# Expert tokens gathered and combined by one-hot products on chip, 64 slots per expert, experts in order of count

**Profile.** The page is one execution under the profiler, slowest core; times in us unless marked ns, Lnnn a source line. Parts: engine busy times, 40 slices in busy tenths (PEclk is TensorE's granted clock), DMA queues, the critical chain, the costliest instruction groups (busy, mean ns, idle before and its releaser), DMA issues.

```text
span 1391.1 us, 39777 instructions
## 1 busy us (share of the span) xinstructions
PE 1289.3 (93%) x17288; PEld 713.9 (51%) x17288; DVE 466.5 (34%) x893; ACT 267.5 (19%) x602; POOL 195.0 (14%) x281
## 2 busy tenths in 40 slices
PE   4898999975999999999999999999999999999970
PEld 1796566762444454444555444445555554455540
DVE  0112455446223323323223323323223323323226
ACT  1124444123111111111111111111111111111102
POOL 2205120601000000011000000010000000110003
PEclk9898999985999999999999999999999999999995
DMA  9955487126999999999999999999999999999966
GB/s 334 380 189 180 168 275 239 50 91 259 361 421 420 419 420 419 420 419 418 419 420 419 420 420 420 419 420 417 419 420 420 419 420 419 420 420 418 418 257 226
DMA packets 91310, 498.35 MB, mean 358 GB/s; under 512 B 11876, under 2 KB 15092, under 8 KB 41280
## 3 DMA queue, kind: packets, MB, share of 16 engines
q1 hardware_dynamic: 69552, 437.98, 77.3%
q0 software_dynamic: 13328, 39.04, 7.9%
q10 hardware_dynamic: 8400, 20.93, 4.0%
HBM read 475.57 MB, written 23.25 MB: 359 GB/s over the span
## 4 chain that ended last, share of the span: by engine, by line
PE 85%; DMA 5%; DVE 4%; issue 1%; ACT 1%; SPq 1%; POOL 0%; DVEq 0%; ACTq 0%; POOLq 0%
PE ps L1770 45%; PE ps L1783 15%; PE ps L1788 7%; PE ps L1482 4%; DMA ring<-in_moe_w 4%; PE ps L1695 3%; PE ps L1444 2%; PE ps L1651 1%; PE ps L1427 1%; PE ps L1579 1%; SPq L497 1%; PE ps L1522 1%; DVE y_got L1382 1%; DMA hm<-in_uq_w 1%; PE ps L1757 1%
## 5 line engine op out<-in xcount | busy, mean ns | idle before, releaser
L1770 PE MATMUL ps<-ring,xT 128*32 128x256 f32 x9216 | 507.4, 380 | 4.6 <-DVE xT L1307 3.9
L1770 PEld LDWEIGHTS ps<-ring,xT 128*32 128x32 f32 x9216 | 298.1, 110 | 222.6 <-issue 29.3
L1783 PE MATMUL ps<-y_got,aT 128*32 128x512 f32 x2048 | 243.3, 592 | 0.0
L1335 DVE TENSOR_TENSOR raw<-ps,bias_row 128x768 f32<-128x768 f32 x64 | 61.3, 958 | 471.5 <-PE ps L1770 471.5
L1770 PE MATMUL ps<-y_got,xT 128*32 128x256 f32 x3072 | 171.6, 379 | 0.0
L920 ACT ACTIVATE sig<-glu 128x384 f32<-128x384 f32 x64 | 33.6, 525 | 575.3 <-DVE glu L1338 575.3
L1770 PEld LDWEIGHTS ps<-y_got,xT 128*32 128x32 f32 x3072 | 100.3, 110 | 65.4
L1788 PE MATMUL ps<-y_got,aT 128*32 128x512 f32 x1024 | 133.4, 592 | 0.0
L1783 PEld LDWEIGHTS ps<-y_got,aT 128*32 128x32 f32 x2048 | 66.1, 110 | 120.2 <-issue 113.3
L646 POOL COPY cur_idx<-slot_tok 128x3 int32 x32 | 5.9, 185 | 836.2 <-DVE xT L1307 836.2
L650 POOL DMA_INDIRECT x_slots<-h_rows,cur_idx x96 | 92.0, 959 | 45.9 <-POOL cur_idx L646 25.0
(11 more groups left out here) (270 smaller groups left out, 923.9 us busy)
## 6 DMA issues: line engine op xcount, KB each, us to landing
ring<-in_moe_w SPq DMA_DIRECT2D x192, 1024.0 KB, 18.9
y_got<-in_moe_w SPq DMA_DIRECT2D x192, 1024.0 KB, 20.0
ring<-in_ada_w SPq DMA_DIRECT2D x24, 1024.0 KB, 7.2
y_rows<-y_blk ACTq DMA_DIRECT2D x32, 384.0 KB, 7.1
ring<-in_in_w SPq DMA_DIRECT2D x6, 960.0 KB, 13.6
y_rows<-qabs POOLq DMA_DIRECT2D x15, 384.0 KB, 12.7
latT<-in_cache_lat_t POOLq DMA_DIRECT2D x8, 512.0 KB, 3.9
lat<-in_cache_lat POOLq DMA_DIRECT2D x8, 512.0 KB, 3.8
```

The source lines that it names most:

```text
L1335: nc.vector.tensor_tensor(raw[:, f], gate_up(f), bias_row[:, f, :].unsqueeze(1).to_broadcast([P, NSUB, 2 * P]), ALU.add).then_inc(S["gu_em ...
L1770: ins = nc.tensor.matmul(out.rearrange("p (a n) -> p a n", a=8), xT[:, g, 2 * j + k, :], w[:, k, :, q, :], start=(j == 0 and k == 0), stop ...
L1783: nc.tensor.matmul(main[q * SUB:(q + 1) * SUB, :], a_of(kt0 + k, g), w[:, k, c, :], start=(first and k == 0), stop=(last and k == 1))
```

**Timings so far.**

| | before |
|---|---|
| time, median of 3 runs | 1392.42 us (1390.86 to 1392.72) |
| span of the profiled execution (its own time) | 1391.1 us |
| TensorE (PE) busy | 1289.3 us, 93% |
| VectorE (DVE) busy | 466.5 us, 34% |
| ScalarE (ACT) busy | 267.5 us, 19% |
| GpSimd (POOL) busy | 195.0 us, 14% |
| bytes moved | 498.35 MB, mean 358 GB/s |
| chain that ended last | PE 85%, DMA 5%, DVE 4% |

**Task.**

```python
def clamped_swiglu(gu):
    glu = jnp.minimum(gu[..., :D_FF], SWIGLU_LIMIT)
    lin = jnp.clip(gu[..., D_FF:], -SWIGLU_LIMIT, SWIGLU_LIMIT)
    return glu * jax.nn.sigmoid(SWIGLU_ALPHA * glu) * (lin + 1)

def moe_ffn(h, w_router, b_router, w_gate_up, b_gate_up, w_down, b_down):
    logits = (h @ w_router + b_router).astype(jnp.float32)
    top_val, top_idx = lax.top_k(logits, TOP_K)
    gate = jax.nn.softmax(top_val, axis=-1)
...
    def expert_block(args):
        tok, e = args
        gu = h[tok] @ w_gate_up[e] + b_gate_up[e]
        return clamped_swiglu(gu) @ w_down[e] + b_down[e]
...
    y = y * slot_w[:, None].astype(y.dtype)
    return jnp.zeros_like(h).at[slot_tok].add(y)
```

**Modification.** Token rows no longer pass through memory. For each block VectorE builds one-hot matrices from a token's position within an expert: TensorE multiplies them with the kept rows `h` to gather a block's slots into PSUM (`gather`), and multiplies gate-weighted, transposed ones with the block's output to add it to every token (`combine`), which VectorE adds to `acc`. Gate-up biases are accumulated in PSUM by TensorE. A block has 64 slots; at four fixed places in the loop stand the four experts with the highest counts, with 96 slots; the first and last places are held by experts 0 and 31. An expert with more tokens than its place holds gets further blocks after the loop. Weights are addressed by the computed order; the first block's units are requested before the router, the second ring lying in memory that attention has left. The cores of the diff:

```diff
-ROW = D // 4
 MAIN = 64
 CAP = 96
-NOVF = NT * P * TOPK // (CAP + 1)
+NSUB = 3
+BIG_AT = (5, 12, 19, 26)
+N_BIG = len(BIG_AT)
+NOVF = NT * P * TOPK // (MAIN + 1)
 NBLK = NE + NOVF + 1
-MID_TOKEN = NT * P // 2
-MID_SLOT = (CAP - 1) / 2
-ROUNDER = 1.5 * 2.0 ** 23
+N_OVER = -(-(NT * P - MAIN) // MAIN)
+FIRST, LAST = 0, NE - 1
 
...
+    key = NE - 1 - e
+    key[FIRST], key[LAST] = 1e6, -1e6
+    rank_at = np.zeros(NE, np.float32)
+    rank_at[list(BIG_AT)] = 1 + np.arange(N_BIG)
+    small = [p for p in range(1, NE - 1) if p not in BIG_AT]
+    rank_at[small] = 1 + N_BIG + np.arange(len(small))
+    rank_at[NE - 1] = NE - 1
+    c["expert_id"] = np.tile(np.stack([key, rank_at, e, MAIN * e])[None], (P, 1, 1))
     c["row_expert"] = np.tile((np.arange(96) % 32).astype(np.float32)[:, None], (1, P))
...
+    GU, XG, YB, GT, MORE, AT = (6, 7), 0, 5, 3, (4, 1), 4
+    Z = ((1, 2), (3, 4), (1, 2))
+
+    def gate_up(f, g):
+
+        return ps[:, GU[f], g * 256:(g + 1) * 256] if g < 2 else ps[:, MORE[f], 0:256]
+
+    def z_pair(t):
+
+        return ps[:, Z[t][0]:Z[t][1] + 1, :].rearrange("p a b -> p (a b)")
+
+    def fori_runs():
+
+        first = 1
+        for n, p in enumerate(BIG_AT):
+            yield first, p, n
+            first = p + 1
+        yield first, NE - 1, None
...
+        for j in range(MOE_UNITS):
+            if j in (2, 3, 4, 5):
+                continue
+            if j < 2:
+                used_up(sp, units[N_PRE - SLOTS + j])
+            else:
+                filled(sp, "oS")
+            nc.sync.dma_start(moe_place(j), moe_w[FIRST, j]).then_inc(moe_sem(j), 16)
+        for j in range(2, SLOTS):
             used_up(sp, units[N_PRE - SLOTS + j])
...
+            nc.sync.dma_start(moe_place(j), moe_w[FIRST, j]).then_inc(moe_sem(j), 16)
+        sp.wait_ge(S["order_ready"], 1)
         with sp.Fori(1, NE) as i:
-            stream(i, i)
-        sp.wait_ge(S["table_ready"], 1)
-        n_ovf = sp.value_load(ovf_table[0:1, NOVF:NOVF + 1], min_val=0, max_val=NOVF)
+            expert = sp.value_load(order_table[0:1, bass.ds(i, 1)], min_val=0, max_val=NE - 1)
+            stream(i, expert)
...
+        def rows_out(i):
+
+            a.wait_ge(S["unit_used"], moe_used(i, MOE_UNITS - 1))
+            nc.scalar.copy(y_blk[:, :], ps[:, YB, :]).then_inc(S["y_copied"], 1)
+
+        def more_rows_out(n):
+
+            nc.scalar.copy(y_more[:, :], ps[:, XG, :]).then_inc(S["more_copied"], 1)
+
...
+        step(nc.vector.scalar_tensor_tensor(picked[:, :, :], ranks, 1.0, chosen[:, :, :], ALU.add, ALU.mult))
+        for t in range(NT):
+            last = nc.vector.tensor_scalar(token_of[:, t, :], slot_ids[:, 0, 0:CAP], picked[:, t, FIRST:FIRST + 1], None, ALU.is_equal)
+        last.then_inc(S["first_ready"], 1)
...
+        step(nc.vector.scalar_tensor_tensor(key, counted, float(NE), expert_ids[:, 0, :], ALU.mult, ALU.add))
+        step(nc.vector.tensor_tensor(key_above[:, :, :], key.unsqueeze(1).to_broadcast([P, NE, NE]),
+                                     key.unsqueeze(2).to_broadcast([P, NE, NE]), ALU.is_gt))
+        step(nc.vector.tensor_reduce(rank, key_above[:, :, :], AX, ALU.add))
+        step(nc.vector.tensor_tensor(col, rank, fold[:, :], ALU.mult))
+        step(nc.vector.tensor_reduce(rank_col, col, AX, ALU.add))
+        step(nc.vector.tensor_scalar(hot_e[:, 0:NE], expert_ids[0:NE, 1, :], rank_col[0:NE], None, ALU.is_equal))
+        nc.vector.tensor_scalar(known[:, 0:NE], hot_e[:, 0:NE], own_id, None, ALU.mult).then_inc(S["order_hot"], 1)
...
+        def turn_x(i):
+
+            v.wait_ge(S["gathered"], i + 1)
+            nc.vector.transpose(xT[:, 0:2].rearrange("p g k c -> p (g k c)"), ps[:, XG, :]).then_inc(S["xT_ready"], 1)
...
+        def prepare(i):
+
+            v.wait_ge(S["slots_turned"], i)
+            for t in range(NT):
+                nc.vector.tensor_scalar(token_of[:, t, :], slot_ids[:, 0, 0:CAP], pos_at[:, t, bass.ds(i, 1)], None, ALU.is_equal)
+            nc.vector.tensor_scalar(sel_e[:, :], row_expert[:, 0:SUB], block_expert[0:96, bass.ds(i, 1)], None, ALU.is_equal)
+            for t in range(NT):
+                last = nc.vector.tensor_scalar(gate_of[:, t, :], slot_ids[:, 1, :], pos_at[:, t, bass.ds(i, 1)],
+                                               gate_at[:, t, bass.ds(i, 1)], ALU.is_equal, ALU.mult)
+            last.then_inc(S["block_ready"], 1)
...
+        def add_rows(i):
+
+            for t in range(NT):
+                v.wait_ge(S["z_done"], i * NT + t + 1)
+                nc.vector.tensor_tensor(acc[:, t, :], acc[:, t, :], z_pair(t), ALU.add).then_inc(S["z_added"], 1)
+
+        def expert_block(i):
+            half(i, 0)
+            half(i, 1)
+            prepare(i + 1)
+            turn_x(i + 1)
+            add_rows(i)
...
+        def big_block(i, n):
+            v.wait_ge(S["more_gathered"], n + 1)
+            nc.vector.transpose(xT[:, 2].rearrange("p k c -> p (k c)"), ps[:, XG, 0:256]).then_inc(S["more_xT_ready"], 1)
+            for t in range(NT):
+                last = nc.vector.tensor_scalar(gate_more[:, t, :], slot_ids[:, 2, :], pos_at[:, t, i:i + 1], gate_at[:, t, i:i + 1],
+                                               ALU.is_equal, ALU.mult)
+            last.then_inc(S["more_gates"], 1)
+            for f in range(2):
+                half(i, f)
+                swiglu(n, f, "more_")
+            prepare(i + 1)
+            turn_x(i + 1)
+            add_rows(i)
...
+        def add_gated(i):
+
+            for t in range(NT):
+                v.wait_ge(S["z_done"], i * NT + t + 1)
+                nc.vector.tensor_tensor(acc[:, t, :], z_pair(t), gate_f[:, t // 2, :], ALU.mult).then_inc(S["z_added"], 1)
+                v.wait_ge(S["z_added"], i * NT + t + 1)
+                nc.vector.tensor_tensor(x[:, t, :], x[:, t, :], acc[:, t, :], ALU.add).then_inc(S["x_added"], 1)
...
+        def bias_products(groups):
+
+            for f in range(2):
+                for g in groups:
+                    for q in range(4):
+                        nc.tensor.matmul(gate_up(f, g)[q * SUB:(q + 1) * SUB, :], sel_e[:, :], bias_gu[:, f, q, :],
+                                         start=(g != 1), stop=False, skip_group_check=True)
+
+        def gather(groups, out):
+
+            for n, g in enumerate(groups):
+                for t in range(NT):
+                    cols = h[:, t, :].rearrange("n (k q c) -> n q k c", k=KT, q=4)
+                    for q in range(4):
+                        dst = out[q * SUB:(q + 1) * SUB, n * 256:(n + 1) * 256].rearrange("p (k c) -> p k c", k=KT)
+                        ins = nc.tensor.matmul(dst, token_of[:, t, g * SUB:(g + 1) * SUB], cols[:, q], start=(t == 0),
+                                               stop=(t == NT - 1))
+            return ins
+
+        def turn_gates(src):
+
             for t in range(NT):
-                ins = nc.tensor.matmul(out[t * NE:(t + 1) * NE, 0:P], hot_gate[:, t * TOPK + k, :], ident[:, :], start=(k == 0),
-                                       stop=(k == TOPK - 1))
...
+        def gate_up_products(i, n, groups=(0, 1)):
+
             f, j = n // 4, n % 4
             w = moe_place(n).rearrange("p (k a q n) -> p k a q n", k=2, a=8, q=4)
             for k in range(2):
-                for g in range(NSUB):
+                for g in groups:
                     for q in range(4):
-                        out = gate_up(f)[q * SUB:(q + 1) * SUB, g, :]
+                        out = gate_up(f, g)[q * SUB:(q + 1) * SUB, :]
                         ins = nc.tensor.matmul(out.rearrange("p (a n) -> p a n", a=8), xT[:, g, 2 * j + k, :], w[:, k, :, q, :],
-                                               start=(j == 0 and k == 0), stop=(j == 3 and k == 1))
-            ins.then_inc(S["unit_used"], 1)
-
...
+        def down_products(n, out):
+
             w = moe_place(n).rearrange("p (k c n) -> p k c n", k=2, c=2)
             kt0 = 2 * (n % 4)
             for k in range(2):
                 for c in range(2):
                     for g in range(2):
                         q = 2 * c + g
-                        nc.tensor.matmul(main[q * SUB:(q + 1) * SUB, :], a_of(kt0 + k, g),
-                                         w[:, k, c, :], start=(first and k == 0), stop=(last and k == 1))
-            for k in range(2):
+                        ins = nc.tensor.matmul(out[q * SUB:(q + 1) * SUB, :], a_of(kt0 + k, g), w[:, k, c, :],
+                                               start=(n == 8 and k == 0), stop=(n == 11 and k == 1))
...
+        def combine(i, more=False):
+
+            for t in range(NT):
+                if t == 2:
+                    pe.wait_ge(S["z_added"], i * NT + 1)
                 for c in range(2):
...
+                    r = slice(64 * c, 64 * c + 64)
+                    out = ps[:, Z[t][c], :]
+                    ins = nc.tensor.matmul(out, gate_slots[r, t * P:(t + 1) * P], y_blk[r, :], start=True, stop=not more)
+                if more:
```

(234 more changed lines are left out.)

528 lines of the change are left out of this document (202 added, 326 removed).

**Predicted.** In the expert loop TensorE and the transfers at 420 GB/s were both taken as full. From 1392 us, gains of 13 us at the start, 17 in the loop and 24 at the end gave 1338 us, range 1306 to 1374.

**After the run.** Change in run time: -3.8%.

The kernel after takes 1339.34 us (median; 1336.52 to 1340.41), the kernel before 1392.43 us: a ratio of 0.9619, 95% interval 0.9606 to 0.9631.

What follows compares the result with a forecast made beforehand.

Steps and rivals of the forecast that it cites:

- The price of a block: Expert loop: an ordinary block sums to 26.7 us on TensorE plus 1.9 us of waiting, 28.6 us; with 96 slots 44 us.
- the loop: Expert loop: 40 + 27 x 28.6 + 4 x 44 = 988 us instead of 1005, a gain of 17 us.
- the end: Behind the loop: store, gather and weighting of rows, 40 us, become about 17 us; 24 us gained.
- the start: Ahead of the loop: 22.4 us from `chosen` to the first product become about 9, a gain of 13 us.
- The combine: In each block: 12 instructions of 512 columns take 2.6 us if the two row halves run side by side.
- The wait for VectorE: End of each block: three additions over 1024 columns must empty the banks before the next block's transposes; 1.9 us added.
- The floor of a block is 30.0 us: Expert loop, also after the change: a block's 12.58 MB of weights at 420 GB/s need 30.0 us.
- The other side: If two experts hold more than 64 tokens outside the large places, each costs another block, about 32 us; time about 1402 us.

**Why the prediction was right, and where its terms were off.**

**The outcome.** 1338 us was predicted, 1339.34 us measured. The price of a block and what sets it were right; that the total came within 1.4 us is partly luck, as the loop gained 5.0 us more than forecast, and the end 5.1 us and the start 1.4 us less. The cause of the loop's part, 22 of 52.5 us, is that one change lowered two limits at once. In the kernel before, TensorE's products filled 31.24 us of a block and the transfers about 31.9 us. Halving the weight bytes alone saved 2.7 us, leaving out the products of the third slot group alone 4.4 us, both together 301.8 us (one run). The change takes the token rows off the transfers, 39 MB with the zeros written into their buffer, which leaves 30.0 us of weights per block, and takes TensorE to 28.79 us in a 64-slot block. By these runs either half alone would have met the other limit. The remaining 30.5 us lie outside the loop: 11.6 us ahead of it, 18.9 us behind it; there the traces show the transfers of token rows and the tables for them gone, but no run took these parts apart.

**The price of a block: right as a sum.** The forecast added up the products by durations from the trace and a wait for VectorE.

| | forecast | measured |
|---|---|---|
| gate-up of a 64-slot block | 13.7 | 13.83 |
| down | 6.9 | 6.87 |
| gather | 2.6 | 2.70 |
| combine, biases, transposes and the wait | 2.6 + 0.9 + 1.9 | 5.39 |
| 64-slot block | 28.6 | 28.79 |
| 96-slot block | 44 | 43.8 |
| first block | 40 | 38.4 |

The combine was priced on the condition that its two halves of 64 rows run side by side: its first eight products took 1.99 us, where one after the other would need eight steps of 0.43 us, 3.4 us (a step as in the down products: 64 in 6.87 us, four side by side). The Trainium skill, "TensorEngine Tiling (Array Packing)", section "Tiling Modes", lists two independent tiles of 64x128; the trace agrees.

The wait for VectorE is real: with the additions cut to half the columns a block took 27.72 us instead of 28.79 us and the kernel 1308.83 us. Its size was missed. It was put at 1.9 us ahead of the next block's transposes; the trace shows TensorE idle for 0.47 us ahead of the third token group's products and for 0.78 us ahead of the transposes, 1.25 us in all. The combine, the biases and the transposes themselves take the other 4.1 us, where 3.5 us were forecast. The two misses cancel, so that 5.4 us came out right by luck. An addition of 1024 columns takes 1.22 us and one of 512 columns 0.69 us, so halving it saves less than half. The Trainium skill, "VectorE: DVE Perf Modes", section "The TRN2 errata", gives (N + 151) / 0.96 ns for a float32 addition of N columns, 1.22 and 0.69 us; the trace agrees with both, here with one operand in PSUM.

**"The floor of a block is 30.0 us": too strong.** The 64-slot blocks run at 28.79 us, below the time of their weights, and TensorE never waits for a transfer. The floor holds for the average. By these figures the transfers fall behind by 6 x 1.2 = 7.2 us over the six 64-slot blocks between two large places, the twelve-unit ring holds 30 us, and a large block of 43.8 us fills it again (the DMA share drops to 0.91 there). The sum did not suffer, because it took the block times from TensorE. That TensorE and not the stream sets the loop after is shown by four more 96-slot places: 60.0 us more in the trace, 15.0 us each, with nothing given back. There is little room below: six small blocks and a large one take 216.5 us, and with the additions halved they took 210.1 us, 30.0 us a block, which is the time of their weights, still without a wait for a transfer.

The transfers ran at 419 to 423 GB/s for hundreds of us, in a kernel that runs on one core. The Trainium skill, "DMA: Bandwidth & Descriptors", section "Where 436 GB/s comes from", names about 358 GB/s per core as what binds transfers from memory; the same page, in its section "Bandwidth", gives that figure for two cores of a pair that stream at once, and 425 GB/s for 16 MB with one. The trace agrees with the latter. By 358 GB/s a block's weights would need, as an estimate, 12.58 MB / 358 GB/s = 35.1 us; the measurement decides.

**The start: its size was right, its end moved.** From the choice of experts to the first product 22.4 us were to become 9; they became 8.2. But the choice itself came 2.6 us later than before. The delay is 1.3 us at the first projection product (44.27 against 42.94 us) and 3.0 us at the query projection, which waits for a weight transfer that took 8.8 us instead of 7.6 us. The longer transfer goes with the change: it took 8.7 to 9.1 us in all three traces taken with the start of the kernel after, and 7.5 to 7.6 us in all four with that of the kernel before. Why is not shown. The moment of the choice itself varies between runs of the same start, from 318.7 to 321.0 us with the old one and from 320.9 to 324.8 us with the new one, so the 2.6 us are not a fixed price. So 11.6 us were gained instead of 13.

**The end: mis-sized.** 24 us of gain were forecast, 18.9 us came. The stretch behind the last down product, counted to the end of the last norm product, was to fall from 40 to 17 us, which is 23 and not 24 us; counted so, it fell from 39.6 to 20.8 us (to the end of the span from 42.7 to 23.8 us). The 17 us were not added up from terms, so which was missed cannot be said exactly, but the trace shows two delays. VectorE first has the earlier sums to add to `x` and is not free for the combine's result until 1318.68 us, about 2 us after the first group's combine is done. And the final norms of the three token groups follow one another, 3.6 us each from 1327.03 to 1334.22 us, because ScalarE squares the next group only behind the store of the one before; the kernel before ran the first two between the weightings of the rows.

**The loop: off in the other direction.** 17 us of gain were forecast, 22.0 us came. The sum counted the gather and combine of all 32 blocks in the loop; the last block has no gather, and its combine lies in the end stretch, so that it takes 20.9 us and not 28.6 us. Against these 7.7 us stand 4.9 us by which the other 26 ordinary blocks together were longer than forecast; the first and the large blocks were 2.4 us shorter. That loop and end miss by 5 us each in opposite directions is luck: together 41 us were forecast and 40.9 us measured.

**The other side** did not occur: the trace has 32 blocks and no further one, so every expert fitted its place.

**What to carry to other kernels.**

Where an engine and the transfers are both full, price both per block before cutting either: here each cut alone was worth 2.7 and 4.4 us, and both together 302 us. A block may run faster than its bytes arrive: here six in a row each took 1.2 us less than their weights, because a longer block followed and the ring covered the shortfall; then the average counts. Look for the second limit where the lead runs out, here in the last four blocks of the loop, not in its middle.

**What the runs showed of the hardware that was not expected.**

Half a weight unit took more than half the time of a whole one. With whole units (1,024 KB, 8 KB a partition) the loop showed a DMA share of 1.01 at 419 GB/s; with only the first half of each (512 KB, 4 KB a partition) 0.71 at 225 GB/s and, when TensorE asked for more, 0.93 at 320 GB/s. Scaled to a full share that is, as an estimate, some 320 to 345 GB/s, so half the bytes kept the DMA engines busy for 0.60 to 0.66 of the time. Whether the shorter row, the smaller transfer or the half that is skipped does it was not tried.
